# Even mixer's input projection: five more slots as three f32r products, with POOL making the low parts

### Which function is being tuned?

```python
h_lat = modulate_2(rms_norm(x, norm1_g[i]), sh1, sc1)
h_ctx = modulate_2(rms_norm(ctx, norm1_g[i]), mods_c[0], mods_c[1])
# even_mixer
p_lat = h_lat @ w_in          # [256, 1024] @ [1024, 2560]
p_ctx = h_ctx @ w_in
conv_ctx = conformer_conv(p_ctx[..., :EV_Q0], conv_w, conv_b, ln_g, ln_b)   # columns 0 to 1023, 31 taps
o_ctx = diff_attend(qk_heads(p_ctx[..., EV_Q0:EV_K0]), k_ctx, v_ctx, lam)   # then q, k and v
```

### What was edited?

Slots 5 to 9 get a high part (an f32r copy by ScalarE, in two buffers used in turn, each free once the slot two before has been multiplied) and a low part (weight less high part, an f32r tensor_tensor by POOL, 128x2048), and TensorE multiplies each as three f32r products. The POOL program gets these five subtractions between its two other parts. ScalarE makes a high part ahead of, and behind each of, its query and key copies.

```diff
--- before.py
+++ after.py
@@ -949,6 +949,9 @@
                     s.wait_ge(self.x + ".hi", i)
                     g.tensor_tensor(low, src, high.bitcast(F32), SUB).then_inc(*s.done(self.x + ".lo", i))
                     self.made += 1
+
+            def make_pool(self, g, s, n):
+                self.make_dve(g, s, n)
 
         def from_ring(name, n):
             i = slot(name, n)
@@ -2551,6 +2554,11 @@
         def even_splits():
             return InPlace("ev", ev.names, lambda i: (ev.low[:, (18360, 23904)[i]:(20408, 25952)[i]], []), None, from_ring)
 
+        ev.later_names = [("ev_in", i) for i in range(5, 10)]
+
+        def even_later_splits():
+            return InPlace("el", ev.later_names, lambda i: (ev.low[:, (18360, 23904)[i % 2]:(20408, 25952)[i % 2]], [("ev.in", 3 + i, 1)]), None, from_ring)
+
         ev.C_low, ev.oD_low = [ev.low[:, 25952 - at:25952 - at + 2048].rearrange("p (m t) -> p m t", m=4) for at in (4096, 2048)]
         ev.parts = {"C": (HT_low[:, 0:4, 256:512], ev.C_low[:, :, 256:512]), 1: (HT_low[:, 4:8, 256:512], ev.oD_low[:, :, 256:512]),
                     0: (ev.low[:, 14264:15288].rearrange("p (m t) -> p m t", m=4), ev.oD_low[:, :, 0:256])}
@@ -2584,14 +2592,25 @@
                     up3(g, w.pair(n - 3), (ev.hhi, ev.hlo), h * 128, b.ap[:, :]).then_inc(
                         *s.done("ev.in", n, h, frees=(slot("ev_in", n),) if h else ()))
 
+            later = even_later_splits()
+
+            def rows3_later(n):
+                for h in range(2):
+                    b = counts.take("ev.in", n, h)
+                    s.wait_emptied(b).wait_ge("el.lo", n - 5)
+                    up3(g, later.pair(n - 5), (ev.hhi, ev.hlo), h * 128, b.ap[:, :]).then_inc(
+                        *s.done("ev.in", n, h, frees=(slot("ev_in", n),) if h else ()))
+
             def tokens(n):
                 i = slot("ev_in", EV_V[n])
-                wait_slot(s, i)
+                s.wait_ge("el.lo", EV_V[n] - 5)
+                v = [x.rearrange("p (k c) -> p k c", k=8) for x in later.pair(EV_V[n] - 5)]
                 for x in range(4):
                     if x % 2 == 0:
                         b = counts.take("ev.v", n, x // 2)
                         s.wait_emptied(b)
-                    ins = proj_tm(g, i, 0, 256, b.ap[:, (x % 2) * 256:(x % 2) * 256 + 256], x * 128)
+                    ins = mm(g, b.ap[:, (x % 2) * 256:(x % 2) * 256 + 256],
+                             [q for k in range(8) for q in three([y[:, k, x * 128:x * 128 + 128] for y in (ev.hhi, ev.hlo)], [y[:, k, :] for y in v])])
                     if x % 2:
                         ins.then_inc(*s.done("ev.v", n, x // 2, frees=(i,) if x == 3 else ()))
 
@@ -2656,8 +2675,7 @@
             for n in (3, 4):
                 rows3(n)
             for n in range(5, 8):
-                begin(n)
-                rows(n, 0, 512)
+                rows3_later(n)
             bg.go()
             tokens(0)
             bg.go()
@@ -2758,12 +2776,15 @@
                         *s.done("ev.u", m, empties=("ev.in", EV_U[p], h)))
                     w.make_act(g, s, 2)
                 gate(p)
+            later = even_later_splits()
+            later.make_act(g, s, 1)
             for n in range(4):
                 for h in range(2):
                     i = EV_Q[0] + n
                     s.wait_ge("ev.in", i, h)
                     g.activation((ev.qT if n < 2 else ev.kT)[:, 2 * (n % 2) + h, :], counts.bank("ev.in", i, h)[:, :], ACT.Copy,
                                  scale=0.125 if n < 2 else 1.0).then_inc(*s.done("ev.qk", 2 * n + h, empties=("ev.in", i, h)))
+                later.make_act(g, s, n + 2)
             s.wait_ge("ev.lam0")
             g.activation(ev.lam[:, 0:2], ev.lam[:, 0:2], ACT.Exp).then_inc(*s.done("ev.lam1"))
             for n in range(2):
@@ -2801,6 +2822,9 @@
             v.make_act(g, s, 4)
             s.wait_ge("ev.og", 3)
             g.activation(ev.parts[1][0], ev.oD[:, :, 256:512], ACT.Copy).then_inc(*s.done("ev.high", 1))
+
+        def even_pool(g, s):
+            even_later_splits().make_pool(g, s, 5)
 
         def even_dve(g, s, bg):
             norm_dve(g, s, "even", HT, mod_weight("ada0", 0))
@@ -4176,6 +4200,7 @@
             g.memset(hy.SC1, 0.0).then_inc(*s.done("sc.zero0"))
             g.memset(SC2[:, :, :], 0.0).then_inc(*s.done("sc.zero"))
             hybrid_pool(g, s)
+            even_pool(g, s)
             odd_pool(g, s)
 
         for engine_, who_ in ((tensor, "T"), (vector, "V"), (scalar, "A"), (pool, "G"), (sync, "S")):
```

### Where does the old version spend its time?

One profiled execution on the slowest core, in us unless ns is written; L12 is line 12 of the kernel. 1 busy time (PEld: TensorE's weight loads), 2 busy tenths in 40 slices (PEclk: granted clock), 3 DMA queues, 4 the chain that ended last, 5 costly groups with the idle time before them and its releaser, 6 DMA issues.

```text
span 2696.0 us, 50402 instructions
## 1 busy us (share of the span) xinstructions
PE 2612.8 (97%) x22466; PEld 1890.8 (70%) x22466; DVE 1265.9 (47%) x1987; ACT 822.3 (30%) x1231; POOL 53.7 (2%) x39
## 2 busy tenths in 40 slices
PE   8999999989999999999999999999999999989998
PEld 6889998968333333333333666799999987778998
DVE  3678777565101101101101497656555586554554
ACT  3534335453100000000000303544444453332443
POOL 0000000000000000000000000000000000141000
PEclk9999999999999999999999999999999999999999
DMA  9867767637899999999999423464555441003650
GB/s 377 323 248 299 281 250 281 261 114 297 344 386 420 421 420 421 420 420 420 421 421 420 185 94 119 178 237 179 197 185 176 153 161 44 1 19 123 253 188 32
DMA packets 95201, 686.92 MB, mean 255 GB/s; under 512 B 10624, under 2 KB 11776, under 8 KB 11904
## 3 DMA queue, kind: packets, MB, share of 16 engines
q1 hardware_dynamic: 94400, 681.35, 63.9%
q10 hardware_dynamic: 576, 2.26, 0.2%
HBM read 682.52 MB, written 1.05 MB: 254 GB/s over the span
## 4 chain that ended last, share of the span: by engine, by line
PE 83%; DMA 5%; DVE 5%; SPq 3%; ACT 3%; issue 1%; POOL 0%; DVEq 0%; ACTq 0%
PE ps L548 39%; PE ps L2286 14%; PE ps L968 13%; PE ps L2311 5%; DMA ring<-W 4%; PE ps L848 3%; SPq L4109 3%; PE ps L561 2%; PE ps L2314 2%; PE ps L1771 1%; DMA AR<-W 1%; PE ps L814 1%; PE ps L2294 1%; DVE FR L920 1%; ACT AR L1966 0%
## 5 line engine op out<-in xcount | busy, mean ns | idle before, releaser
L2286 PE MATMUL ps<-AR 128*32 128x512 f32 x2520 | 404.4, 593 | 11.2 <-DMA AR<-W 5.8
L548 PE MATMUL ps<-FR,FR 128*128 128x256 f32 x3120 | 388.8, 284 | 1.2 <-DVE FR L920 0.8
L548 PEld LDWEIGHTS ps<-FR,FR 128*128 128x128 f32 x3120 | 380.2, 192 | 3.3 <-issue 2.7
L920 DVE TENSOR_TENSOR FR<-ring,FR 128x2048 fp32r<-128x2048 f32 x129 | 294.1, 2291 | 143.0 <-ACT FR L904 142.9
L968 PE MATMUL ps<-FR,FR 128*128 128x256 f32 x2832 | 349.1, 283 | 0.0
L2286 PE MATMUL ps<-ring,AR 128*32 128x512 f32 x1960 | 344.5, 592 | 3.5 <-DMA ring<-W 2.1
L2406 DVE TENSOR_TENSOR AR<-AR,ps 128x256 f32<-128x256 f32 x70 | 29.6, 423 | 675.2 <-ACT AR L2369 359.4
L968 PEld LDWEIGHTS ps<-FR,FR 128*128 128x128 f32 x2832 | 343.8, 192 | 0.0
L904 ACT ACTIVATE FR<-ring 128x2048 fp32r<-128x2048 f32 x129 | 244.2, 1906 | 99.8 <-PE ps L968 81.2
L2286 PEld LDWEIGHTS ps<-AR 128*32 128x32 f32 x2520 | 110.5, 110 | 220.7 <-issue 218.5
L2369 ACT ACTIVATE AR<-ps 128x256 f32<-128x256 f32 x70 | 27.0, 386 | 654.1 <-PE ps L2286 654.1
(11 more groups left out here) (514 smaller groups left out, 3525.2 us busy)
## 6 DMA issues: line engine op xcount, KB each, us to landing
ring<-W SPq DMA_DIRECT2D x457, 1024.0 KB, 6.7
AR<-W SPq DMA_DIRECT2D x189, 1024.0 KB, 24.2
XT<-XIN ACTq DMA_DIRECT2D x2, 1024.0 KB, 8.6
cst<-CS SPq DMA_DIRECT2D x1, 1843.0 KB, 17.6
out<-XT SPq DMA_DIRECT2D x4, 256.0 KB, 2.2
sml<-SM SPq DMA_DIRECT2D x1, 970.5 KB, 13.7
cst<-CS ACTq DMA_DIRECT2D x1, 144.5 KB, 7.8
sml<-SM ACTq DMA_DIRECT2D x1, 16.0 KB, 5.2
```

The costliest lines, as they stand in the source:

```text
L548: ins = g.matmul(out, l, r, **kw)
L920: g.tensor_tensor(lo, src, hi.bitcast(F32), SUB).then_inc(*s.done(self.x + ".lo", i, frees=sl))
L2286: ins = g.matmul(bank.ap[group(i), :], mo.hg[e % 2][:, 4 * h + k, group(t)], w[n][:, k, :], start=j == 0 and k == 0, stop=j == 1 and k == ...
```

### How fast was the old version?

| what | us | share |
|---|---|---|
| measured, median of 3 | 2696.63 | |
| the profiled execution: its own time | 2697.85 | |
| the profiled execution: span | 2696.0 | 100% |
| PE busy | 2612.8 | 97% |
| DVE busy | 1265.9 | 47% |
| ACT busy | 822.3 | 30% |
| POOL busy | 53.7 | 2% |
| DMA queue 1, share of 16 engines | | 63.9% |

### Faster or slower?

The edit cost 1.3% of the run time.

The kernel takes 2735.82 us (median of four runs, 2735.24 to 2738.66), the kernel before 2698.03 us (four runs). The ratio is 1.0134, with a 95% interval of 1.0112 to 1.0155: slower by 37.8 us, where 16.4 us were forecast.

What follows compares the result with a forecast made beforehand. TensorE was taken as busy throughout the stage with VectorE's taps beside it, and VectorE's stops as delaying the last slot: 2696.6 + 16.1 (later scores) + 1 (clock) = 2713.7 us; predicted 2713 us, between 2701 and 2722.

Steps and rivals of the forecast that it cites:

- The three products give back 2.7 us a slot, 13.4 us in all.: Projection slots 5 to 9: three f32r products take 11.3 us instead of 13.98 us for the f32 product, on TensorE.
- High parts fit on ScalarE.: Projection stage: ScalarE has room for the high parts of the five slots, 1.90 us each.
- A subtraction takes 4.84 us.: POOL's 128x2048 low part takes 4.84 us, in time for TensorE, which needs 11.3 us for a slot.
- The two engines don't run side by side, and a tap is held as a tensor_tensor is.: Convolution: a tap reads two SBUF tensors, so it stands still beside POOL like a tensor_tensor (2.66 us against 1.23 us).
- VectorE stops for each of the five, so the taps end 24.2 us later, and the low parts are made in time for TensorE.: Convolution: VectorE stops 5 x 4.84 = 24.2 us for POOL's subtractions, so it ends at 1658.05 instead of 1633.85.
- The forecast case: Convolution: VectorE, not POOL, stops for all five subtractions, 24.2 us, and the scores start 16.1 us later.
- The last slot waits for VectorE's release, and 1 us for the clock.: Rotation: the last product waits until 1658.5, ends at 1669.8 instead of 1653.67; idle TensorE loses an estimated 1 us of clock.
- The other side: taps don't stop for POOL, 2688.5 us.: Convolution still ends at 1633.85, last product runs 1634.3 to 1645.6, 8.1 us earlier; chance of faster 0.09.

Runs made afterwards that it cites:

- the three other changed kernels: The kernel after with VectorE waiting ahead of every fourth tap (2716.82 us), with POOL writing zeros (2691.76 us), or with the low parts on VectorE (2706.16 us).

### Why the prediction missed: VectorE and POOL exclude each other, and the taps won

**The main cause.** Two of POOL's five subtractions, which make the low parts, stood still while VectorE ran its chain of convolution taps, and TensorE waited 18.57 + 24.18 = 42.75 us for these low parts. A subtraction took 4.6 us with VectorE idle, but 27.0 and 32.6 us beside the taps. In this kernel each of the two got in only where VectorE waited for its own last operation or was through with the taps. With VectorE waiting for its own last tap ahead of every fourth one, and nothing else changed, each subtraction took at most 5.05 us, TensorE waited for none, and the kernel took 2716.8 us in place of 2735.8 us. With POOL writing zeros instead of subtracting it took 2691.8 us, 7.5 us less than the kernel before.

The sum of the change, by the start of the attention scores behind the projection's last slot (a slot is one 128x2048 piece of the weights, numbered 0 to 9), which moved by 39.9 us:

- waits of TensorE for low parts: + 42.75 us
- the five products: 11.2 to 11.6 us each in place of 13.8 to 14.0 us, about - 13 us
- products at a lower clock behind the two waits (granted 0.81 and 0.86 while they ran): 13.75 and 13.15 us in place of 11.2 us, + 4.5 us
- ahead of the stage: + 5.0 us in the profiled execution (its first f32r product at 1561.3 instead of 1556.3)

These give 39.3 us. The 5.0 us arise far ahead of anything the change touches, by 680 us of the span, where the granted clock of 570 to 600 us was 0.73 against 0.94 before. No run here says why the clock was lower there. In the three other changed kernels the stage started 0.1 to 1.6 us later than before. The span moved by 37.7 us, 2.2 us less than the scores. That difference lies behind the last operation of VectorE, from whose end to the end of the span it was 4.9 us before and 2.7 us after; nothing here says why.

**Point by point.**

- *The three products give back 2.7 us a slot, 13.4 us in all.* Right but for 0.6 us: at the full clock the five take about 56.6 us in place of 69.4 us. With POOL only writing, TensorE was through with slot 8 early enough to wait 6.28 us at the rotation, the step in which it and VectorE meet.
- *High parts fit on ScalarE.* Right: 1.90 us each, made before the slot ahead was through.
- *A subtraction takes 4.84 us.* Right for one that is let in: 4.61 us with VectorE idle.
- *The two engines don't run side by side, and a tap is held as a tensor_tensor is.* Right: with VectorE waiting for its own last tap ahead of every fourth one, a tap took 5.11 us in place of 0.74 us once POOL was in.
- *VectorE stops for each of the five, so the taps end 24.2 us later, and the low parts are made in time for TensorE.* This is the step that failed. I took from a single tensor_tensor of VectorE beside POOL, in a later stage of the kernel before, that whoever waits is VectorE. In that row POOL was running when VectorE came. The same rows hold the other case too: two of POOL's operations took 5.70 us there, where two out of five in a row took 4.84 us, so POOL had waited about 0.9 us in its turn. Here the taps were running when POOL came, they start 0.66 us apart at a length of 0.74 us, and POOL was let in between none of them. The taps ended at 1647.24, only 13.4 us later than before: 5.0 us from ahead of the stage, and 9.3 - 1.1 = 8.2 us from two tensor_scalar operations halfway through the taps, where VectorE had waited for its own last operation. The loss came through POOL, on TensorE's side. The forecast case came out only in the kernel in which VectorE waits ahead of every fourth tap: five stops of 4.4 us, taps 25.8 us later, 2716.8 us against a forecast of 2713.
- *The last slot waits for VectorE's release, and 1 us for the clock.* Not what happened: TensorE came to the rotation last, and VectorE had waited 31.9 us for it. The clock cost 4.5 us; no row stood behind the 1 us.
- *The other side: taps don't stop for POOL, 2688.5 us.* It left out that POOL may be the one that stops. Where the taps don't stop and POOL doesn't either, with POOL writing only, the time was 2691.8 us, a gain of 7.5 us where 8.1 us were put. The closeness is in part luck: in the profiled execution the scores started 2.5 us earlier, and the rest of the gain arose behind them.

The Trainium skill, page "SBUF — State Buffer", section "Who interferes with whom", says that a VectorE instruction with two SBUF inputs contends with a GpSimd instruction that reads SBUF, not with one that only writes, and that issue order decides who blocks. The runs agree with the first: 27.0 and 32.6 us for subtractions, 1.81 us for each memset, beside the same taps. They agree with the second only in part. POOL waits where the taps were first, and with VectorE's waits put in, a tap that starts behind POOL's subtraction waits 4.4 us for it. But in the unbroken chain about 32 taps that started behind slot 5's subtraction passed ahead of it (21.4 us at 0.66 us each), so there the order of issue doesn't say who waits.

### What carries over to other kernels?

Before work is moved to POOL, look at what VectorE runs at that time: if POOL's operation reads SBUF and VectorE runs a chain of operations with two SBUF inputs, they did not overlap here, and where VectorE never waited for its own last operation POOL waited for the chain's end, not for one operation. Ask which of the two is waited for, and by whom: here the kernel in which VectorE stopped was 19.5 us slower than the kernel before, the one in which POOL stopped 37.8 us (5.0 us of them from ahead of the stage). And price the engine that comes second: even with POOL held by nothing, of the 13 us taken from TensorE about half went into a wait for VectorE's taps.

### What did the runs show of the hardware?

- In a chain of up to 60 VectorE taps without a wait for the one just ahead (started 0.66 us apart, 0.74 us long) a waiting POOL subtraction wasn't let in for up to 28 us. With VectorE waiting for its own last tap ahead of every fourth one (0.04 us between end and start in the timeline, 0.12 us in the pace) each was let in within 0.5 us. In four of five cases that was not at the wait but between two overlapping taps behind it, so the gap alone is not the reason; which it is stays open.
- Once it was in, VectorE stood still for 4.1 to 4.4 us, scalar_tensor_tensor (5.11 us in place of 0.74 us) as well as tensor_scalar with one tile read (4.60 and 4.79 us in place of 0.54 us).
- Between two POOL subtractions in a row one waiting VectorE operation was let in: the first tensor_scalar ended 0.3 us after slot 5's subtraction, and only the next one stood behind slot 6's, which took 4.75 us.
- A POOL memset of 128x2048 took 1.81 us beside the same taps, and they were not slowed (at most 0.76 us). A tensor_scalar with one tile read was held by it: 1.71 us in place of 0.54 us. Whether a POOL operation with a single input would be held wasn't tried.
